# Where the forget gate's weights are loaded: behind the experts' pairs, or inside the first expert loop

**Trace summary.** One profiled execution on the slowest core, in us unless ns is written; L12 is line 12 of the kernel. 1 busy time (PEld: TensorE's weight loads), 2 busy tenths in 40 slices (PEclk: granted clock), 3 DMA queues, 4 the chain that ended last, 5 costly groups with the idle time before them and its releaser, 6 DMA issues. The chain is left out here.

```text
span 2035.4 us, 32033 instructions
## 1 busy us (share of the span) xinstructions
PE 1627.6 (80%) x12521; PEld 981.0 (48%) x12522; DVE 645.7 (32%) x1742; ACT 277.4 (14%) x601; POOL 332.5 (16%) x408
## 2 busy tenths in 40 slices
PE   6997988597788887777679977776687899887765
PEld 4455654354455454443345655644444555544432
DVE  0211235611413332221522154427312233321126
ACT  0221201110101111010002133211011011110100
POOL 3000100122222222221000110000222222222220
PEclk8998989699999999998879988887899999999998
DMA  9469883799999999995826299976699999999966
GB/s 348 172 260 352 307 317 105 307 418 423 424 386 388 416 420 407 399 392 204 313 88 219 91 348 370 374 280 238 262 422 424 408 423 400 422 419 406 408 252 232
DMA packets 113892, 674.02 MB, mean 331 GB/s; under 512 B 26327, under 2 KB 38743, under 8 KB 73460
## 3 DMA queue, kind: packets, MB, share of 16 engines
q1 hardware_dynamic: 66448, 570.19, 69.9%
q10 hardware_dynamic: 21556, 55.96, 8.1%
q0 software_dynamic: 25776, 46.27, 6.3%
HBM read 651.03 MB, written 46.94 MB: 343 GB/s over the span
## 5 line engine op out<-in xcount | busy, mean ns | idle before, releaser
L2357 PE MATMUL bank<-ring,work 128*64 128x256 f32 x4128 | 486.8, 389 | 110.8 <-DMA ring<-in_exp_w 107.8
L2357 PEld LDWEIGHTS bank<-ring,work 128*64 128x64 f32 x4128 | 329.0, 140 | 305.4 <-issue 122.3
L2369 PE MATMUL bank<-ring,work 128*64 128x512 f32 x1032 | 250.6, 603 | 63.6 <-DVE work L1791 60.3
L2085 PE MATMUL bank<-ring,uT 128*128 128x512 f32 (+1 forms) x896 | 253.8, 499 | 5.4 <-DVE u L1508 4.4
L825 POOL DMA_INDIRECT work<-u_d,work x128 | 129.4, 1011 | 773.9 <-DVE work L1759 421.0
L1759 DVE COPY work<-work 128x1 int32<-128x1 int32 (+1 forms) x128 | 19.3, 153 | 658.9 <-ACT work L1214 658.1
L2085 PEld LDWEIGHTS bank<-ring,uT 128*128 128x128 f32 (+1 forms) x896 | 118.1, 168 | 131.6 <-issue 112.1
L832 POOL DMA_INDIRECT pair_d<-work x128 | 133.1, 1040 | 114.8 <-issue 75.2
L2369 PEld LDWEIGHTS bank<-ring,work 128*64 128x64 f32 x1032 | 73.7, 136 | 150.8 <-issue 145.9
L1208 ACT COPY work<-bank 128x512 f32<-128x512 f32 x128 | 75.1, 587 | 367.3 <-PE bank L2369 367.2
L2349 PE MATMUL bank<-ident,work 128*128 128x128 f32 x516 | 97.5, 312 | 16.2 <-DMA work<-u_d,work 16.2
(11 more groups left out here) (367 smaller groups left out, 1549.0 us busy)
## 6 DMA issues: line engine op xcount, KB each, us to landing
ring<-in_exp_w SPq DMA_DIRECT2D x128, 2048.0 KB, 21.4
ring<-in_exp_w SPq DMA_DIRECT2D x128, 1024.0 KB, 20.8
ring<-in_ada_w SPq DMA_DIRECT2D x24, 2048.0 KB, 10.6
ring<-in_cache_k SPq DMA_DIRECT2D x64, 512.0 KB, 10.7
ring<-in_cache_v SPq DMA_DIRECT2D x64, 512.0 KB, 10.4
ring<-in_gla_w_in SPq DMA_DIRECT2D x6, 2048.0 KB, 17.8
ring<-in_kv_w_mod SPq DMA_DIRECT2D x4, 2048.0 KB, 11.4
work<-pair_d ACTq DMA_DIRECT2D x4, 2048.0 KB, 9.6
```

The lines of the kernel that those rows point to most:

```text
L2085: ins = mm(out, uT[:, c, t0:t0 + r], ring_pair(unit)[:, c, cols], start=(c == 0), stop=(c == KT - 1), skip_group_check=(t == ST))
L2357: ins = mm(psum[s][64 * c:64 * c + 64, 0:2 * P].rearrange("p (a n) -> p a n", a=2), xT[:, s, j * P + 64 * half:j * P + 64 * half + 64], gu ...
L2369: ins = mm(psum[3 + s][64 * c:64 * c + 64, :], hT[:, s, 64 * f:64 * f + 64], w[:, f, c * 512:(c + 1) * 512], start=(f == 0), stop=(f == 1) ...
```

**Timings so far.**

| what | value |
|---|---|
| median of 3 runs | 2035.49 us (2031.2 to 2037.06) |
| the profiled execution's own time | 2036.97 us |
| its span, first to last instruction | 2035.4 us |
| busy share of the span: PE, DVE, POOL, ACT | 80%, 32%, 16%, 14% |
| mean granted clock of PE | 0.927 of full speed |
| DMA traffic | 674.02 MB, mean 331 GB/s |
| q1 (SP), q10 (ACT), q0 (POOL): share of the 16 DMA engines | 69.9%, 8.1%, 6.3% |

**Reference program.**

```python
def _shared_kv(x, silu_c, kv_w_mod, kv_b_mod, kv_w, fox_b_f):
    m = (silu_c @ kv_w_mod + kv_b_mod)[:, None, :]
    sh, sc = jnp.split(m, 2, axis=-1)
    p = (x * (1 + sc) + sh) @ kv_w
    k = p[..., :FOX_DIM]                      # 1024 columns
    v = p[..., FOX_DIM:2 * FOX_DIM]           # 1024 columns
    logf = log_sigmoid(p[..., 2 * FOX_DIM:] + fox_b_f)   # 8 columns
```

**Modification.** The load of `kv_w_rest` into `w_small` is taken from behind `load_pairs(0)` and issued behind `load_modulation(2, 1, "kv")` in `experts(0)`, by the same engine on the same queue, with the same semaphore. Nothing else is different.

```diff
                 if l == 0:
                     wait(act, "weighed", 1)
                     load_modulation(2, 1, "kv")
+                    act.dma_start(w_small[:, :, 0:FH], W["kv_w_rest"][0].rearrange("p (c n) -> p c n", c=KT))\
+                       .then_inc(sem("router_loaded"), 16)
                 for i in range(SHARED_FROM, SHARED_TO):
...
             experts(0)
             overflow(0)
             load_pairs(0)
-            act.dma_start(w_small[:, :, 0:FH], W["kv_w_rest"][0].rearrange("p (c n) -> p c n", c=KT))\
-               .then_inc(sem("router_loaded"), 16)
             std_tile(1, 0)
             std_tile(1, 1)
             turned_tile("kv", 0)
```

**Effect.** New time over old: 0.9937, so faster.

The changed kernel's median is 2024.02 us against 2035.49, in nine runs each: a ratio of 0.9937 (95% interval 0.9911 to 0.9964), 0.6% faster, where 2021.7 was predicted. The ratio is taken over all executions, not from the two medians, whose quotient is 0.9944; as a time it is some 13 us. Single executions spread widely, before (2029.77 to 2046.43) and after (2011.11 to 2031.87).

What follows compares the result with a forecast made beforehand. The prediction took the stage between the expert loops to be held by PE's wait for one late-landing load, with a half-speed clock behind it. Gain 15.1 less 1.3 in the loop made 13.8 us: 2035.49 to 2021.7, range 2015.5 to 2028.5.

Steps and rivals of the forecast that it cites:

- The wait, 12.48 us: Between the expert loops, PE's wait at 1015.37 for the forget gate's weights goes, a gain of 12.48 us.
- The small matmuls and the first product: Behind the turn: they start at 1015.37, clock falls at 1018.2, first product copied at 1028.7; gain 15.1 us including the wait.
- Rival A: Clock stays at 2.4 GHz through small matmuls and first product: 16.7 us net gain, 2018.8 us; chance 0.20.
- The choice between 12.5 and 18.0: Gain between clock as before (12.5 us) and clock holding (18.0); prediction took 15.1, as 8-column matmuls don't hold the clock.
- the signs that were named beforehand: Among them: no PE wait for `w_small`, clock falling among small matmuls, first product copied 13 to 16 us sooner.
- The loop, 1.3 us: First expert loop: the moved load's 1024 small packets cost DMA time that is not hidden, taken as 1.3 us.
- the bound from the earlier trace rows: DMA time of one small packet in the expert loop: at most 21 ns, giving 1.3 us for 1024.
- Rival C: In the expert loop every engine alternates small and large packets, 0.55 us a turn: slower, 2055 us; chance 0.05.
- The late landing: Load's old place: one DMA engine finished its pairs late, then alternated one small packet with each large one of `kv_w`.
- 0.55 us a turn: Cost of a large packet beside the late load, 16.5 us / 30, used as the price of a turn.
- The sum: Whole kernel: 15.1 - 1.3 = 13.8 us gained, median 2035.49 becoming 2021.7 us.

Runs made afterwards that it cites:

- experiment 4: Kernel before, with the `w_small` load issued ahead of the six loads of pairs instead of behind them, nothing in the loop: 0.9935 of before.
- experiment 6: Kernel before, load in its old place, but the first two tiles' forget-gate matmuls moved behind the first four products on PE: 0.9935 of before.
- experiment 8: Kernel before, load in its old place, but into its own tile as 128 packets of 256 bytes instead of 1024 of 32: 0.9923 of before.
- experiment 5: Changed kernel, plus a second load in the old place into other columns, with no wait of PE on it: 0.9925 of before.
- experiment 1: Changed kernel run again without edit, for a second profile: 0.9934 of before, median 2022.39 us.
- experiment 3: Changed kernel plus seven more loads of the same weights, all at once beside the first in the expert loop: 0.9994 of before.
- experiment 9: Changed kernel plus seven more loads, one behind each of seven written-out steps of the expert loop: 0.9948 of before.
- experiment 7: Kernel before with both edits: the load in the loop and the small matmuls behind the first four products: 0.9927 of before.

**Why the prediction was right, and where its terms were off.**

*The wait, 12.48 us.* Right. Two profiles of before have 12.5 and 12.8; moving the load (change, experiment 4), hiding its wait (6) or shrinking its tail (8) each remove it, and each comes out between 0.9923 and 0.9937 of before. Putting the packets back without the wait (5) gives nothing back.

*The small matmuls and the first product.* The prediction counted 13.3 us from the end of the turn (1015.37) to the copy (1028.7). It is 13.8 in seven profiles without the wait (after, experiments 1, 3, 4, 5, 8 and 9), and in each of the seven the clock falls among the small matmuls, is at half speed for 6.8 us and is back within the first product. Half of that stretch, 3.4 us, on top of the 10.4 at full speed makes the 13.8; the prediction had a stretch of 5.4 us (1018.2 to 1019.6, and 4.0 in the product). Taken from the 28.4 and 29.9 of before, the gain is 14.6 to 16.0, where 15.1 was said. Rival A, that the clock holds, would have needed 10.4; it falls.

The choice between 12.5 and 18.0 was right, but the earlier trace rows don't bear it: there the clock falls at 1117.2, and the first matmul 8 columns wide begins only behind that, at 1117.43. What ran ahead of it were transposes, with pauses of 0.98, 0.32 and 0.51 us. To that extent it was lucky. What bears it out came later: with the products right behind the turn (experiments 6 and 7) the clock does not fall there, and falls only where the small matmuls now stand.

Of the signs that were named beforehand, one came out for one profile only. Counted from the scatter, the first product's copy came 14.9 us sooner than before in the second profile of the changed kernel, but 11.7 in the first, short of the 13 to 16 (from the first pair's landing 14.8 and 11.6), because there the clock fell already in the combining.

*The loop, 1.3 us.* Too much; this term was mis-sized. Experiment 9 puts it at some 0.4 us a load: the loop is longer by 6.5 ns of one of the 16 engines for each packet (2.9 us x 16 / 7168), where the bound from the earlier trace rows was 21 ns. That is no exact price, since it rests on one profile of a stage that scatters by 2.5 us; but 21 ns would have made the loop 9.4 us longer. That bound charged the small packets with nine large ones of the pairs on the same queue (999 less 990). What a small packet itself takes can be read in the loop of the changed kernel, from the DMA view of 600 to 610 us (packets, MB, share of 16 engines):

```profile
q10 hardware_dynamic: 321, 0.01, 1.8%
```

That is 1.8% of 16 x 10 us for 321 packets, 9.0 ns each, and there only small ones stood on that queue; the last line of the earlier trace rows gives the same (1.2% of 16 x 1.5 us for 32). For 1024 it is 0.6 us, if nothing hides it. The Trainium skill's figure, "DMA: Bandwidth & Descriptors" (Bandwidth, Measured), is 10.5 ns a packet, for a 4 KB load issued from GpSimd. The measured 9.0 is near it, and decides. The same page of the Trainium skill (Specifications) has the rule that transfers under 512 B miss line rate; it decided nothing here.

Rival C, the slower end, falls by experiments 3 and 9, but half of its picture is true. In the loop of the changed kernel the small packets are strung out among the experts' large ones: by the trace they run from 581.3 to 625.3 us, where in experiment 4 they all run within 0.8 us, and the load lands 57.8 us behind its issue. What C had wrong is the price: the engines go on with the large packets meanwhile (373 GB/s at 600 to 610 us), and a small one takes its own 9 ns.

*The late landing.* The turn-taking was inferred from packet counts, and the times of the single packets in the trace of before show it. Of the 1024 packets of 32 bytes, 960 ran before 1005.5 (the 990 of the earlier trace rows count 30 of 4 bytes) and 64, a sixteenth, after 1008. Of these the first 33 started in turns 0.62 us apart, mostly one a turn, while a 16 KB packet of `kv_w` takes 0.61; the last 31 ran within 0.2 us at 1027.1 to 1027.3, when `kv_w` was through. The load's semaphore rises in sixteen steps, fifteen at 1005.5 to 1006.1 and the last at 1027.8. So a sixteenth of the load comes late and the rest doesn't, which is what one late engine of the 16 would do, as the prediction read it. The trace doesn't say which engine a packet ran on, and why one should be late is not shown. The prediction's 0.55 us a turn was a little low: 59 of the 479 packets of the other queue are small (88 less 29), which leaves 26 large ones for each engine in 16.5 us, 0.63 us.

Experiment 8 shows that the landing depends on how the same bytes are cut into packets. It doesn't confirm a turn for each packet: its last eight ran within 0.2 us of one another (1005.16 to 1005.36), where eight turns of 0.62 would take 5 us, and so it landed ahead of the expected 1009. Count and size changed together there, and why those eight did not take turns is not shown. The Trainium skill, "DMA: Bandwidth & Descriptors" (Queues, rings and completion order), says that an engine goes round-robin between the queues it has work for, and drains a packet of typically 9 to 17 descriptors (single transfers) at each turn. The trace of before agrees with the round-robin; its turns of mostly one transfer of 32 bytes differ from the 9 to 17, and the measurement decides.

*The sum.* 15.1 - 1.3 = 13.8 us were forecast; the medians give 11.5, and the ratios of the change and of experiment 1, 0.63 and 0.66%, some 13 us. With 15.1 - 0.4 it would have been 14.7, inside the interval of both; whether the last one or two microseconds are noise is not shown. The first profile alone would have led astray in the other direction: 5.1 us.

**What to carry to other kernels.**

A small load is as late as its packets: where it shares the DMA engines with a stream of large packets, each of its packets can wait for a large one (0.62 us a turn here), so count packets, not bytes. Look whether an in-order engine stands in front of such a load, and then either issue it a little earlier, lay its destination out so that it needs few packets, or put work that doesn't need it in front of the wait: any one sufficed here, and a second added nothing. Judge a change of half a per cent by stages and by several executions; one profile's span here understated the change by some 8 us.

**What the runs showed of the hardware that was not expected.**

Issuing a DMA can hold the engine that issues it. Seven loads of 1024 packets each, right behind one another, held ACT for 35.4 us (experiment 3), where one took 0.6; spread over the loop, where a load landed 24 to 64 us behind its issue, single issues still took up to 17 us (experiment 9). In experiment 3 the last four of the seven, issued from 596.4 on, when the earlier ones were landing (595.0 to 597.5), took 0.7 us each again. That fits a queue with only so much room, which small packets fill while they drain slowly beside large ones; no run here tests it, and the room was not measured.
